# A 288-byte gap behind the attention bias in a one-layer decoder kernel

**Profile.** The page is one execution under the profiler, slowest core; times in us unless marked ns, Lnnn a source line. Parts: engine busy times, 40 slices in busy tenths (PEclk is TensorE's granted clock), DMA queues, the critical chain, the costliest instruction groups (busy, mean ns, idle before and its releaser), DMA issues.

```text
span 509.3 us, 8378 instructions; the slowest of 8 cores (505.3 to 509.3 us)
## 1 busy us (share of the span) xinstructions
PE 492.7 (97%) x2528; PEld 414.4 (81%) x2528; DVE 384.0 (75%) x494; ACT 330.2 (65%) x471; POOL 35.7 (7%) x66
## 2 busy tenths in 40 slices
PE   6889999999999999999999999999999999999995
PEld 5678888888888888988999888888888778768783
DVE  1778656776987778566988987985944979789894
ACT  3677344346445434488787888777764797778783
POOL 0103210110110000101121001100000000000000
PEclk9799999999999999999999999999999999999998
DMA  6999988546655745538967787897899789999971
GB/s 147 330 331 267 319 263 270 156 161 221 175 178 186 248 129 207 201 107 301 287 220 247 241 264 237 271 322 276 246 329 332 205 297 255 343 333 326 323 275 42
DMA packets 35243, 125.67 MB, mean 247 GB/s; under 512 B 4288, under 2 KB 4672, under 8 KB 34816
## 3 DMA queue, kind: packets, MB, share of 16 engines
q1 hardware_dynamic: 33504, 120.34, 72.6%
q0 software_dynamic: 1408, 4.46, 3.7%
q10 hardware_dynamic: 288, 0.34, 0.2%
HBM read 124.53 MB, written 0.59 MB: 246 GB/s over the span
## 4 chain that ended last, share of the span: by engine, by line
PE 72%; DMA 14%; DVE 5%; issue 4%; ACT 3%; SPq 0%; DVEq 0%; ACTq 0%
PE bank L422 20%; PE bank L424 19%; PE bank L423 19%; DMA raw<-in_weights 14%; PE bank L462 4%; DVE wsp L1082 3%; PE bank L463 2%; ACT wsp L803 1%; PE bank L645 1%; PE bank L525 1%; PE bank L488 1%; PE bank L749 1%; PE bank L631 1%; PE bank L543 1%; PE bank L730 1%
## 5 line engine op out<-in xcount | busy, mean ns | idle before, releaser
L803 ACT ACTIVATE wsp<-raw 128x1024 fp32r<-128x1024 f32 x214 | 222.6, 1058 | 102.8 <-PE bank L424 82.3
L1082 DVE TENSOR_TENSOR wsp<-raw,wsp 128x1024 fp32r<-128x1024 f32 x214 | 253.1, 1225 | 20.8 <-ACT wsp L803 19.6
L422 PE MATMUL bank<-wsp,hT 128*128 128x512 f32 x376 | 150.4, 400 | 6.6 <-DVE wsp L1133 4.6
L424 PE MATMUL bank<-wsp,hT 128*128 128x512 f32 x376 | 147.6, 392 | 0.0
L423 PE MATMUL bank<-wsp,hT 128*128 128x512 f32 x376 | 147.3, 392 | 0.0
L422 PEld LDWEIGHTS bank<-wsp,hT 128*128 128x128 f32 x376 | 71.0, 189 | 25.7 <-issue 11.9
L424 PEld LDWEIGHTS bank<-wsp,hT 128*128 128x128 f32 x376 | 71.0, 189 | 15.3
L423 PEld LDWEIGHTS bank<-wsp,hT 128*128 128x128 f32 x376 | 71.3, 190 | 13.6
L422 PE MATMUL bank<-wsp,actT 128*128 128x512 f32 x132 | 53.6, 406 | 0.3 <-DVE actT L1117 0.3
L424 PE MATMUL bank<-wsp,actT 128*128 128x512 f32 x132 | 52.1, 395 | 0.0
L423 PE MATMUL bank<-wsp,actT 128*128 128x512 f32 x132 | 52.1, 394 | 0.0
(11 more groups left out here) (172 smaller groups left out, 552.2 us busy)
## 6 DMA issues: line engine op xcount, KB each, us to landing
raw<-in_weights SPq DMA_DIRECT2D x217, 512.0 KB, 6.9
ahead<-in_weights SPq DMA_DIRECT2D x3, 1024.0 KB, 12.0
rep<-rel_dram POOLq DMA_DIRECT2D x32, 64.0 KB, 5.1
xs<-in_x SPq DMA_DIRECT2D x1, 1024.0 KB, 18.2
memtok<-in_mem POOLq DMA_DIRECT2D x1, 1024.0 KB, 11.6
memx<-in_memT POOLq DMA_DIRECT2D x1, 1024.0 KB, 17.2
early<-in_xT SPq DMA_DIRECT2D x3, 256.0 KB, 9.4
raw<-in_weights SPq DMA_DIRECT2D x2, 256.0 KB, 4.9
```

What stands on the lines that cost most here:

```text
L422: pe.matmul(o, lhs[0], rhs[0], start=start, stop=False)
L424: return pe.matmul(o, lhs[1], rhs[0], start=False, stop=stop)
L803: e.activation(wsp[:, n % SPLIT, 0, :], come(n), ACT.Copy).then_inc(high_made, 1)
L1082: e.tensor_tensor(wsp[:, n % SPLIT, 1, :], come(n), wsp[:, n % SPLIT, 0, :].bitcast(F32), ALU.subtract).then_inc(low_made, 1)
```

**Old kernel.**

| | before |
|---|---|
| median of 3 runs | 512.12 us (511.56 to 517.79) |
| profiled execution, its own time | 511.02 us |
| span of the slowest core in it | 509.3 us |
| spans of the 8 cores | 505.3 to 509.3 us |
| VectorE busy | 384.0 us (75%) |
| ScalarE busy | 330.2 us (65%) |
| granted TensorE clock, mean of the slowest core | 0.990 |

**Computes.**

```python
x += 0.5 * SwiGLU_1(RMSNorm(x))                       # D_MODEL 1024, D_FF 2816
h  = RMSNorm(x)
q, k, v, C, B, u, g_attn, g_conv = split(h @ w_in)
a  = sliding_window_gqa(q, k, v)                      # window 128, T5 relative bias, sinks
c  = B * conv3_causal(C * u)
x += (sigmoid(g_attn) * a + sigmoid(g_conv) * c) @ w_out
x += cross_attention(RMSNorm(x), RMSNorm(mem))        # 4 heads, 256 memory tokens
x += 0.5 * SwiGLU_2(RMSNorm(x))
out = RMSNorm(x)
```

**Patch.** One tensor of 72 floats (288 bytes) per partition, which nothing reads or writes, is declared between the region of `bias` and the region that holds `actT` and `qT`. Every tensor declared after it moves up by 288 bytes: that whole shared region, and the small ones behind it (`ident`, `ones`, `diag`, `tabs`, the statistics). No instruction is added, removed or reordered. `raw`, `wsp`, `xs`, `hT`, `memhT`, `kmT` and `bias` stay where they are. By its title the change puts `actT` and `qT` 128 bytes past a multiple of 512.

```diff
 GAIN_MEM = 4
+GAP = 72
@@
         bias, vm = overlay([("bias", [P, HEADS, KEYS + 1], F32)], [("vm", [P, MT, D], F32)])
+        sb("gap", [P, GAP])
         (sil, act, actT, early, memx, memtok, hot, inrange, rep,
          qtok, att, qT, pt, xqT, kz, vv, cv, ktok, gc, rbc, cuw, cuv, ahead_pad, ahead) = overlay(
```

**After the run.** Run time stayed within half a per cent, down by 0.34%.

| | before | after |
|---|---|---|
| median of 21 executions | 512.54 us | 510.57 us |
| ratio of after to before | | 0.9966 (95% interval 0.9950 to 0.9981) |
| profiled execution, its own time | 511.02 us | 514.81 us |
| spans of the 8 cores in it | 505.3 to 509.3 us | 506.3 to 512.9 us |

The kernel is 0.34% faster, 1.7 us (1.0 to 2.6 by the interval). Ratios, intervals and mean spans in this document leave out the executions in which a lower granted clock slowed a die; the medians include them. The profiled execution after is longer than the median because of one core: core 7 took 512.9 us. Between 495 and 500 us its TensorE was busy for 3.2 of 5 us; from 500 us on its mean granted clock was 0.76, between the two levels of 1.2 and 2.4 GHz, and some of its `actT` matmuls took 628 ns. The other seven ended by 510.0 us.

A forecast was written before the change was run, and what follows sets the result against it. TensorE, busy 492.7 of 509.3 us, bounds the kernel; 396 x 5 ns and 48 x 6 ns give 2.3 us, of which 1.9 us reach the end: 510.2 us predicted, 8 times in 10 between 507.5 and 512.8.

The forecast's parts named there:

- Reading the cost from the kernel before: One matmul line, same shape and moving operand: median 389 ns with hT stationary, 394 with actT, 395 with qT.
- The rival that the prediction named: For actT and qT matmuls: the difference belongs to the stage, not the address; the time then stays at 512 us.
- The feared opposite: TensorE's stationary reads meet more VectorE and ScalarE writes: 8 ns more on each of 444 matmuls, 516 us.
- the residue of `hT`: By declared sizes, if starts round to 32 bytes, actT and qT get hT's residue; their matmuls fall to about 389 ns.
- an odd multiple of 32: Old start of actT and qT, 352 bytes past a multiple of 512, as the prediction described it.
- The forecast of 389 ns: Matmuls with actT or qT stationary were expected to fall to about 389 ns, from 394 and 395 ns.
- The sum: 396 actT matmuls x 5 ns and 48 output projection qT matmuls x 6 ns give 2.3 us.
- How much reaches the end: Nearly all arrives, save in the last stage, where TensorE idles 9 us of 109: 1.9 us off the end, 0.4%.
- The tensors that the prediction set aside: Bias tables, identity and weights fetched ahead also move, but belong to work that is mostly hidden; no size given.

**Why the prediction was right.**

**The main cause.** In this kernel an fp32r matmul that moves 512 columns of a weight block (`wsp`) past its 128x128 stationary piece had a median recorded time of 389 ns when that piece started at a multiple of 128 bytes (128 and 384 past a multiple of 512 were tried) and of 394 to 398 ns when it did not (160, 352 and 448 were tried). From one such matmul's start to the next it was 227 ns and 232 to 235 ns in the median. The gap moved `actT` and `qT` from 352 to 128. With these two tensors alone moved, the kernel took 510.44 us against 513.22 us, ratio 0.9953 (0.9937 to 0.9970); with everything moved except them, the ratio was 0.9989 (0.9976 to 1.0002). The change itself gave 0.9966 (0.9950 to 0.9981), 510.57 us against 512.54 us. `wsp` stayed 128 past a multiple of 512 throughout, so these runs do not tell whether the stationary piece's own address counts or its distance from the moving operand.

**Reading the cost from the kernel before.** The step was to compare one matmul line across three stationary tensors, 389 ns for `hT` and 394 to 395 ns for `actT` and `qT`, and to take the difference for one of address. It was right: after the change all three show 389 ns, and moving `hT` by 32 bytes, in its old stages, took it from 389 to 395 ns. The rival that the prediction named, that the longer matmuls belong to the stage, fell with that last run. The feared opposite, a new address at which these matmuls take 8 ns more than before, did not show up: the most was 3 ns, 398 against 395 ns for one product of `qT` at 448.

**Why the new address is good.** The prediction argued that `actT` and `qT` would get the residue of `hT`, and spoke of the old one as an odd multiple of 32, as if leaving that were the point. The forecast of 389 ns held, but this part was incomplete. The residue of `hT` is not needed, and leaving an odd multiple of 32 is not enough. A gap of 32 bytes, which puts them 384 past a multiple of 512, not where `hT` is, gave 389 ns and a ratio of 0.9960 (0.9945 to 0.9976). A gap of 96 bytes, which puts them 448 past one, an even multiple of 32, gave 394 ns and 1.0007 (0.9992 to 1.0022). What the tried offsets have in common is the multiple of 128.

The Trainium skill, in "SBUF — State Buffer", section "Operand start alignment", asks only that an operand start at a multiple of its element size, and says itself that this is about legality and that its runs timed nothing. All the offsets tried here satisfy it, and the medians differ between them by 5 to 9 ns of 389.

**The sum.** Predicted were 2.3 us of TensorE time, from differences of medians of 5 and 6 ns for 396 and 48 matmuls. By the recorded times, added up, it was 1.9 us on one core: 157.8 to 156.2 us for `actT` and 0.3 us for `qT`. Means were the better measure: between the first down step and the output projection, where TensorE hardly waits, the 264 `actT` matmuls gave 4.3 ns each.

**How much reaches the end.** Predicted were 1.9 us off the end, after 0.4 us for the last stage had been taken from a sum that was itself 0.4 us too large; it was 1.7 us (1.0 to 2.6). Two sizes that were off may have cancelled here: the interval is too wide to say whether anything was lost in the last stage. The part that is certain is that same stretch, from the first `actT` matmul to the first of the output projection, shorter by 1.13 us on average, by 1.0 to 1.2 us on every core. The output projection itself adds 0.3 us on average. What the last SwiGLU gives can't be told from the traces: from the first output projection matmul to the last `actT` matmul, the cores took 167.8 to 169.4 us before, and 168.3 to 170.0 us after on all but core 7, whose clock had fallen. The mean span of the eight cores says a little more: with `actT` and `qT` alone moved it fell by 2.0 us (508.7 to 506.8 us), with a gap of 32 bytes by 1.6 us (to 507.1 us), each with a standard error of 0.2 us. The stretch and the output projection account for 1.4 us of that, so some 0.2 to 0.6 us may come from the last SwiGLU, where 132 matmuls of 4.3 ns less would give 0.6 us. The rows of that part show the DMA engines almost always busy, before and then after, in the windows of core 1 (columns: us, busy us with instructions of PE, PEld, DVE, ACT and POOL, granted clock, DMA share, GB/s):

```profile
50.00:210.00 160.00, 160.00 (x757) 132.71 (x756) 116.89 (x147) 74.73 (x89) 13.47 (x27) 1.00 0.68 211
400.00:490.00 90.00, 87.13 (x390) 69.86 (x389) 79.01 (x90) 72.44 (x92) 0.00 (x0) 1.00 0.98 313
```

```profile
50.00:210.00 160.00, 160.00 (x766) 133.99 (x765) 117.98 (x148) 75.13 (x89) 14.55 (x27) 1.00 0.68 211
400.00:490.00 90.00, 87.79 (x393) 70.68 (x392) 79.41 (x90) 72.34 (x92) 0.00 (x0) 1.00 0.98 312
```

Between 50 and 210 us TensorE is full and the DMA engines are at 0.68, so a shorter matmul is a shorter kernel. Between 400 and 490 us they are at 0.98 and 312 to 313 GB/s, and TensorE has idle time, so a shorter matmul could be followed by a longer wait for the next block. That would fit the run with `hT` moved by 32 bytes, where the recorded times of the matmuls grew by 5.4 us on one core and the kernel was only 3.4 us (2.2 to 4.6) longer. It fits less well with the 2.0 us above. No run isolated it, so how much is lost there is not shown.

**The tensors that the prediction set aside.** The identity, the bias tables and the weights fetched ahead moved too, and were said to belong to hidden work. With them moved and `actT` and `qT` put back, the ratio was 0.9989 (0.9976 to 1.0002), which bears that out to about 0.2%.

**What to carry to other kernels.**

If one matmul line shows two medians in the same shape, sort it by its stationary tensor and look at where that tensor starts: here tensors of odd sizes declared earlier (five of 1,548 bytes and `bias` of 16,448) cost 444 later matmuls 4 to 6 ns each, and a gap of 32 bytes took it back. Count the gain in full only where TensorE never waits; whether it arrives where the weights' transfers are at 0.98 was not shown here. When the end differs by a third of a per cent, a stretch between two matmuls of a full TensorE, which here repeated within 0.2 us from core to core, tells kernels apart far better than the time of the whole.

**What the hardware showed that was not expected.**

- A multiple of 64 bytes was not enough: 448 past a multiple of 512 gave 394 ns, 384 gave 389 ns. No run tried 0 or 256, so the period of the pattern may be 128 or 256 bytes.
- The recorded weight load does not show it: 187 to 188 ns in the median at every offset. The 5 ns appear in the matmul rows; in which part of the work they arise, these traces do not tell.
- One moving operand did not care: with `hT` moved by 32 bytes, the matmuls of 260 columns that read it as the moving operand took 334 ns, against 335 ns.
- For the 24 attention score matmuls, also fp32r with 512 columns, the stationary address alone does not decide. Their stationary piece is from `qT`, their moving operand `kz` is in the moved region too, and the rows below are of core 1 for the second of their three products. With both tensors at 352 the median was 391 ns; with both at 128, 390 ns; with `qT` at 128 and `kz` at 352, 395 ns; with `kz` at 128 and `qT` at 352, 393 ns. From one start to the next it was 230, 227, 234 and 233 ns in the median over eight cores. So the moving operand's address, or its distance from the stationary one, counts here. Which of the two, and whether it also holds for `wsp`, no run shows.

```profile
L423 PE MATMUL bank<-kz,qT x8: 387/391/398, 250.8 to 296.1; 128*128 128x512 f32 x8
...
L425 PE MATMUL bank<-kz,qT x8: 389/390/397, 249.7 to 295.0; 128*128 128x512 f32 x8
...
L423 PE MATMUL bank<-kz,qT x8: 393/395/398, 248.3 to 293.7; 128*128 128x512 f32 x8
...
L425 PE MATMUL bank<-kz,qT x8: 390/393/397, 251.0 to 296.3; 128*128 128x512 f32 x8
```

- Not every stationary operand cared either. After the gap, `hot` and `xqT` also start 128 instead of 352 bytes past a multiple of 512, and their matmuls, of 128 columns and, for `xqT`, of 256 float32 columns, kept their medians: 273 ns and then 274 ns for `hot`, 379 ns and 379 ns for `xqT`. The rows of core 1, before and then after:

```profile
L525 PE MATMUL bank<-tabs,hot x64: 222/273/306, 65.7 to 197.3; 128*128 128x128 f32 x64
...
L527 PE MATMUL bank<-tabs,hot x64: 221/274/307, 65.7 to 196.6; 128*128 128x128 f32 x64
```

```profile
L730 PE MATMUL bank<-kmT,xqT x16: 378/379/379, 373.8 to 377.1; 128*128 128x256 f32 x16
...
L732 PE MATMUL bank<-kmT,xqT x16: 377/379/379, 372.5 to 375.7; 128*128 128x256 f32 x16
```
